# A two-layer decoder trunk: each expert's down product moved behind the next expert's gate/up product

### What does this kernel compute?

```python
def hier_moe(x, w_group, w_router, w_gate, w_up, w_down):      # x: 512 tokens, normalised
    g_sel = argmax(x @ w_group)                                # one of 4 groups
    e_top, e_idx = top_k(e_logits_of_that_group, 2)            # two of its 8 experts
    weight = softmax(e_top) * g_w
    for each expert e of 32, over the rows xblk that chose it:
        hid = silu(xblk @ w_gate[e]) * (xblk @ w_up[e])        # 1024 -> 512
        y   = hid @ w_down[e]                                  # 512 -> 1024
    x = x + sum over a token's two experts of weight * y
```

### Which lines change?

On TensorE down(c) leaves expert c's turn and stands directly behind gate_up(c + 1); the gather becomes one piece of 24 products behind hid_turn. The first expert of a layer has no down product before its own in that place, so it skips it. The last but one and the last put their own down product behind their hid_turn, so the last but one has two. ScalarE's copies follow the same order. SP asks for down weights one expert later: D(c + 2) behind both gate/up halves of expert c + 3, and the last ones behind the loop. The gate/up requests go through a new helper `some_rows`, which names the same bytes as rows of 512.

```diff
@@ -1891,10 +1891,15 @@
         x_slot = at(EW, 2 * NT, 2, CAP)
         x_row_f, x_no_row = at(EW + 1024, 1), at(EW + 1025, 1)
 
+        def some_rows(sp, dst, layer, e, n, a, b):
+
+            h = a // 4
+            src = ins[("moe_w_gate", "moe_w_up")[n]][layer, bass.ds(e, 1), h * 512:(h + 1) * 512].rearrange("e (p j) f -> p e j f", j=4)
+            return sp.dma_start(dst.rearrange("p (e j) f -> p e j f", e=1), src[:, :, a - 4 * h:b - 4 * h])
+
         def one_half(sp, t, layer, e, u, n, h):
 
-            src = ins[("moe_w_gate", "moe_w_up")[n]][layer, bass.ds(e, 1), h * 512:(h + 1) * 512].rearrange("e (p j) f -> p e (j f)", j=4)
-            sp.dma_start(wgu[u][:, n, 4 * h:4 * h + 4].rearrange("p (e j) f -> p e (j f)", e=1), src).then_inc(S(f"{t}_{('wgu', 'wgv')[h]}{u}"), 16)
+            some_rows(sp, wgu[u][:, n, 4 * h:4 * h + 4], layer, e, n, 4 * h, 4 * h + 4).then_inc(S(f"{t}_{('wgu', 'wgv')[h]}{u}"), 16)
 
         def half_weights(sp, t, layer, e, u, h):
 
@@ -1991,17 +1996,10 @@
             dve.wait_ge(S(f"{t}_picked"), c + 1)
             pick_ones(e).then_inc(S(f"{t}_ones"), 1)
 
-        def pick_begin(pe, t, c):
+        def picked(pe, t, c):
             pe.wait_ge(S(f"{t}_ones"), c + 1)
             pe.wait_ge(S(f"{t}_rows"), c + 1)
-            pick_rows(range(2))
-
-        def pick_end(pe, t, c):
-            pick_rows(range(2, 3)).then_inc(S(f"{t}_picked"), 1)
-
-        def picked(pe, t, c):
-            pick_begin(pe, t, c)
-            pick_end(pe, t, c)
+            pick_rows().then_inc(S(f"{t}_picked"), 1)
 
         def rows_out(act, t, c):
             act.wait_ge(S(f"{t}_picked"), c + 2)
@@ -2132,6 +2130,10 @@
                 if u == 0 and isinstance(c, int) and c == 0:
                     sp.wait_ge(S(f"{t}_routed"), past("m_routed") + L + 1)
                     sp.dma_start(wd[2][:, 3, :], down[1][:, 1]).then_inc(S("m_wdq"), 16)
+                else:
+                    next_down(c - 1, (u - 1) % RING)
+
+            def next_down(c, u):
                 sp.wait_ge(S(f"{t}_dn"), c + 2 + L * NE)
                 down_weights(sp, t, L, c + RING, u)
             for u in range(RING):
@@ -2141,6 +2143,7 @@
                     next_weights(it * RING + u, u)
             for u in range(NE - RING * TRIPS):
                 next_weights(RING * (TRIPS - 1) + u, u)
+            next_down(NE - RING - 1, (NE - RING - 1) % RING)
 
             def fetch(done):
                 for i in range(NT):
@@ -2227,22 +2230,24 @@
                 mm.then_inc(S(f"{t}_slots"), 1)
 
             def body(e, c, cu, u, after):
+                opening = isinstance(c, int) and c == L * NE
                 gate_up(pe, t, c, cu, u)
-                if isinstance(c, int) and c == L * NE:
+                if not opening and after >= 1:
+                    down(pe, t, c - 1, cu - (u == 0) + L * (uses((u - 1) % RING) - uses(u)), (u - 1) % RING)
+                if opening:
                     pe.wait_ge(S("m_mid"), NT * (L + 1))
                     pe.wait_ge(S("m_lo"), NT * (L + 1))
                     picked(pe, t, c + 1)
                     slot_names()
                 if after >= 1:
                     x_turn(pe, t, c + 1)
-                if after >= 2:
-                    pick_begin(pe, t, c + 2)
                 hid_turn(pe, t, c)
                 if after >= 2:
-                    pick_end(pe, t, c + 2)
+                    picked(pe, t, c + 2)
+                else:
+                    down(pe, t, c, cu, u)
                 if isinstance(c, int) and c == L * NE + 2:
                     pe.wait_ge(S("m_wdq"), 32 * (L + 1))
-                down(pe, t, c, cu, u)
                 if after == 1:
                     pe.wait_ge(S("m_lones"), past("m_lones") + L + 1)
                     for i in range(NT):
@@ -2293,11 +2298,14 @@
                 silu(act, t, c)
                 if isinstance(c, int) and c == L * NE:
                     rows_out(act, t, c + 1)
+                elif after >= 1:
+                    if isinstance(c, int) and c == L * NE + 1:
+                        act.wait_ge(S(f"{t}_routed"), past("m_routed") + L + 1)
+                    y_out(act, t, c - 1, (u - 1) % RING)
                 if after >= 2:
                     rows_out(act, t, c + 2)
-                if isinstance(c, int) and c == L * NE:
-                    act.wait_ge(S(f"{t}_routed"), past("m_routed") + L + 1)
-                y_out(act, t, c, u)
+                else:
+                    y_out(act, t, c, u)
                 if after == 1:
                     act.wait_ge(S("m_lturn"), past("m_lturn") + L + 1)
                     nc.scalar.activation(last_T, bank[7][:, :], ACT.Copy).then_inc(S("m_lT"), 1)
```

### What does the profiler show before the change?

The page is one execution under the profiler, slowest core; times in us unless marked ns, Lnnn a source line. Parts: engine busy times, 40 slices in busy tenths (PEclk is TensorE's granted clock), DMA queues, the critical chain, the costliest instruction groups (busy, mean ns, idle before and its releaser), DMA issues.

```text
span 1634.6 us, 21323 instructions
## 1 busy us (share of the span) xinstructions
PE 1577.5 (97%) x8068; PEld 738.3 (45%) x8072; DVE 484.7 (30%) x1252; ACT 360.8 (22%) x853; POOL 197.6 (12%) x298
## 2 busy tenths in 40 slices
PE   7999989999999999999799999999999999999995
PEld 4545664543333333333445468855433333333332
DVE  1485851531111111111514125734511111111114
ACT  2354461311111111111200246732111111111110
POOL 2240320000000000000102022420000000000000
PEclk9999999999999999999999999999999999999999
DMA  8620127389999999999933320052899999999997
GB/s 244 258 103 7 54 55 308 124 345 420 423 421 421 422 422 422 422 422 419 353 50 104 142 56 1 2 235 78 345 421 421 421 422 421 422 421 422 422 422 310
DMA packets 118314, 474.21 MB, mean 290 GB/s; under 512 B 40822, under 2 KB 47222, under 8 KB 68333
## 3 DMA queue, kind: packets, MB, share of 16 engines
q1 hardware_dynamic: 110156, 456.98, 69.8%
q10 hardware_dynamic: 3136, 8.40, 1.3%
q0 software_dynamic: 4960, 8.04, 1.3%
HBM read 454.84 MB, written 26.77 MB: 295 GB/s over the span
## 4 chain that ended last, share of the span: by engine, by line
PE 67%; SPq 12%; DMA 4%; DVE 3%; issue 1%; ACT 1%; POOL 0%; DVEq 0%; POOLq 0%
PE bank L1951 19%; SPq L1897 10%; PE bank L1964 9%; PE bank L1543 8%; PE bank L1924 8%; PE bank L597 7%; DMA arena<-in_moe_w_up 3%; PE bank L409 3%; PE bank L444 3%; PE bank L1939 2%; SPq L1906 2%; PE bank L426 2%; PE bank L1957 1%; DVE arena L2476 1%; PE bank L458 1%
## 5 line engine op out<-in xcount | busy, mean ns | idle before, releaser
L1951 PE MATMUL bank<-arena 128*64 128x512 f32 x2048 | 451.4, 592 | 6.3 <-DMA arena<-in_moe_w_up 5.9
L1951 PEld LDWEIGHTS bank<-arena 128*64 128x64 f32 x2048 | 143.6, 137 | 302.1 <-issue 291.0
L1964 PE MATMUL bank<-arena 128*64 128x512 f32 x1024 | 230.6, 592 | 2.1 <-DVE arena L2057 2.1
L2053 DVE TENSOR_TENSOR arena<-arena,bank 128x256 f32<-128x256 f32 x64 | 27.0, 422 | 637.2 <-ACT arena L2043 637.1
L1970 POOL DMA_INDIRECT y_d<-arena,slot_row x62 | 60.7, 979 | 857.9 <-ACT arena L2048 830.7
L1924 PE MATMUL bank<-arena 128*64 128x512 bf16 x1272 | 160.1, 381 | 0.2
L1543 PE MATMUL bank<-arena 128*128 128x512 f32 x320 | 139.1, 593 | 0.8 <-ACT arena L321 0.8
L1964 PEld LDWEIGHTS bank<-arena 128*64 128x64 f32 x1024 | 71.9, 137 | 124.1 <-issue 110.5
L2043 ACT ACTIVATE arena<-bank 128x256 f32<-128x256 f32 x64 | 24.6, 384 | 410.5 <-PE bank L1951 410.5
L597 PE MATMUL bank<-arena 128*128 128x512 f32 x256 | 111.8, 594 | 0.0
L895 PE MATMUL bank<-arena 128*128 128x512 f32 (+1 forms) x288 | 105.3, 525 | 0.0
(11 more groups left out here) (319 smaller groups left out, 1505.0 us busy)
## 6 DMA issues: line engine op xcount, KB each, us to landing
arena<-in_moe_w_gate SPq DMA_DIRECT2D x128, 1024.0 KB, 20.2
arena<-in_moe_w_up SPq DMA_DIRECT2D x128, 1024.0 KB, 23.0
arena<-in_moe_w_down SPq DMA_DIRECT2D x62, 2048.0 KB, 23.3
arena<-in_even_w_in SPq DMA_DIRECT2D x4, 2048.0 KB, 8.4
y_d<-arena ACTq DMA_DIRECT2D x2, 4096.0 KB, 16.8
arena<-y_d SPq DMA_DIRECT2D x8, 1024.0 KB, 9.3
arena<-bias_row_d SPq DMA_DIRECT2D x2, 3584.0 KB, 11.9
arena<-in_odd_w_in SPq DMA_DIRECT2D x3, 2048.0 KB, 14.2
```

The source lines that it names most:

```text
L1951: mm = nc.tensor.matmul(bank[1][fh * CAP:(fh + 1) * CAP, :], xeT[:, j, half * CAP:(half + 1) * CAP], wgu[u][:, :, n, fh * FH:(fh + 1) * FH ...
L1964: mm = nc.tensor.matmul(bank[3][dh * CAP:(dh + 1) * CAP, :], hidT[:, j, fh * CAP:(fh + 1) * CAP], wd[u][:, n, dh * 512:(dh + 1) * 512], st ...
```

### How fast was the old version?

| | us |
|---|---|
| median of 3 runs | 1636.38 |
| lowest and highest | 1635.76, 1638.82 |
| the profiled execution | 1636.7 |
| its span, first to last instruction | 1634.6 |
| TensorE busy in it | 1577.5 |
| VectorE, ScalarE, GpSimd busy | 484.7, 360.8, 197.6 |

### What happened to the run time?

Slower: a run takes 0.79% more time than it did.

The changed kernel takes 1650.1 us (median of 4 runs, 1649.3 to 1651.6), the kernel before in the same comparison 1637.5 (4 runs, 1635.8 to 1638.8): a ratio of 1.0079, 95% interval 1.0061 to 1.0096. The profiled execution took 1650.0 us with a span of 1647.9; the one of before 1636.7 and 1634.6, so the two traces are 13.3 us apart.

What follows compares the result with a forecast made beforehand. The prediction took the weight stream to be the bound (15.2 us an expert against TensorE's 14.24). Two layers of stream 0 plus end 10.6 made +21.2 us, so 1657.6 us from the median 1636.38; 8-in-10 range 1650 to 1666.

Steps and rivals of the forecast that it cites:

- a cheaper tail: End of each layer costing less than forecast; for it the range's lower side was widened from 1653 to 1650 us.
- TensorE's period 14.00: Expert loop: one-piece gather saves 0.24 us, so 14.00 us an expert against 14.24, worth zero on the end.
- The stream starts as before: Loop start: G(4) first half (gate/up weights, expert 4) requested at 345.4, D(3) (down weights, expert 3) at 352.3; end unchanged.
- the rival of the short packets: Weight requests as rows of 512 might become 2 KB packets: +22 us a layer, some 1701 us; chance 0.03.
- D(30) lands at 778.1 and TensorE stands 10.7 us: Loop end: expert 30's down weights land at 778.1; TensorE, free at 767.4, idles 10.7 us before down 30.
- Clock 1.7 us: Down product 30: half clock behind the idle stretch adds 1.7 us, bounds 0 to 3.4.
- Scatter to fetch 7.90 us, kept as before: Behind down 30: from output copy at 783.55 through scatter to the fetch of y, 7.90 us, so 791.45.
- the 790 to 792: Sign of a right forecast: the fetch of y, behind the last scatter, asked for at 790 to 792 us.
- Fetch to the first tile 5.0: Layer end: fetch of y releases VectorE's additions after 5.0 us on an empty queue, at 796.4.
- The last expert's path is covered: Gate/up 31 to last products at 797.8, needed only at 801.7, so covered; alone it would set +9.5 us.
- The likeliest case's own range: Slower by the wait for D(30), chance 0.85: 8.2 to 13.9 us a layer, so 1653 to 1664 us.
- The rival in which the shorter period shows: TensorE bounds the expert loop: -7 us a layer from the gather plus fewer waits, 1619 or so; chance 0.07.

Runs made afterwards that it cites:

- b_gu31_first: Changed kernel with down product 30 and its output copy moved behind gate/up 31, requests unchanged; 1651.7 us, ratio 1.0094.
- a_d30_first: Changed kernel with the request for expert 30's down weights moved ahead of expert 31's gate/up weights; 1640.6 us, ratio 1.0027.
- d_down0_early: Kernel before with the first expert's hidden turn and down product ahead of the x turn and gather; 1642.4 us, ratio 1.0038.
- i_down0_routed: Kernel before with down product 0 directly behind gate/up 0 and VectorE's slot work ahead of the x copy; 1638.4 us, ratio 1.0027.

### Why was the prediction right, and where its sizes were not?

The direction and the main mechanism held; one path that was called covered was not, and several sizes were off. The number was also lucky in part. The forecast was 1657.6 us, and 1650.1 lies only 0.1 us inside the stated range of 1650 to 1666, whose lower end had been widened for a cheaper tail without a term that gave one. The loss was 12.6 us and not 21.2. The stream of weights sets the end: the one request moved gives back 9.5 us, and the period of 13.93 us changes nothing until traffic is halved. By the prediction's own steps:

- *TensorE's period 14.00.* It is 13.93: of the 0.31 saved, the gather gives 0.12 (2.83 to 2.71), less than the 0.24 read off the opening's 2.59, and the other 0.19 lies in the turns and the switches between forms, which were left out. The effect on the end was priced at nothing, and that is what it is. That the part alone would cost 2.8 and 3.1 us a layer was not seen; the prediction did name the down product as cover for SiLU and product.
- *The stream starts as before.* G(4)'s first half was asked for at 343.52, D(3) at 350.39; measured from the loop's start 18.5 and 25.4 us, where 345.4 and 352.3, that is 18.8 and 25.7, were predicted. The requests keep their 8 KB: 110156 packets and 456.98 MB on the weights' queue in both kernels, so the rival of the short packets is out.
- *D(30) lands at 778.1 and TensorE stands 10.7 us.* From the loop's start 451.5 us were predicted and 450.9 measured; the waits are 10.89 and 10.88 us.
- *Clock 1.7 us.* Too small: down 30 took 6.65 and 6.13 in place of 3.65, so 3.0 and 2.5. The clock had fallen at 768, already during the wait, and stood at 0.50 until 781, through nearly the whole product. I had taken the loss of another place, where it was 1.7; the measured values lie in the bounds of 0 to 3.4.
- *Scatter to fetch 7.90 us, kept as before.* This is the term that was off most: it is 3.83 (782.55 to 786.38). The scatter's transfer (issue to landing, last column) is in the kernel before

```profile
y_d<-arena,slot_row POOLq DMA_INDIRECT x1, 6.5
```

and in the changed one

```profile
y_d<-arena,slot_row POOLq DMA_INDIRECT x1, 2.4
```

with 0 GB/s moving beside it. All weights had landed by then; I used the empty queue for the fetch and not for the scatter ahead of it, and gave the term no range. It also puts the fetch at 786.38 and not at the 790 to 792 that was to show the forecast right. The fit of the Trainium skill's page "DMA: Bandwidth & Descriptors" (section "Anatomy of one DMA"), 2.0 us plus bytes over 436 GB/s, gives an estimate of 2.3 us for the 0.13 MB of a scatter: the trace agrees on empty queues (2.4 us), and is 4 us above it under load (6.5 us).
- *Fetch to the first tile 5.0.* The shortest landing is 5.4 us. So this path releases the additions at about 791.8.
- *The last expert's path is covered.* It was not. VectorE's instructions stand in program order, and in it the copy of the hidden rows of expert 31 (791.66) stands ahead of the additions. They start 0.70 us behind it, "issue", with no wait for the fetch. The prediction had asked only when the additions need the last *products* (801.7), not what stands ahead of the additions on their own engine. This sets the +8.5 and +7.8; by the landing of 5.4 us in both layers the scatter's path alone would give about +7.5 and +7.2.

Together: 469.8 us from the loop's start to the additions were predicted (796.4 - 326.56). For layer 0, the stream -0.6, the clock +1.3, the scatter -4.1, the fetch +0.4 make 466.8, and the order on VectorE +1.0: 467.8, which is what the trace has. Twice 10.6 became 8.5 and 7.8. The traces differ by 13.3 and not by 16.3 us because of the clock ahead of the loops. The likeliest case's own range of 1653 to 1664 missed 1650.1: it varied the clock and the fetch, and held the scatter, the term that was furthest off, fixed.

The rival in which the shorter period shows (1619) needed the bound to be TensorE. The halved down weights build that case, and there the change gives 18.9 us. Its condition, that the stream end earlier, was stated rightly, and its price of 14 us for the gather was low because the saving is 0.31 us an expert and not 0.24.

No version here that does the whole work is faster than the kernel before. With its end repaired the changed order ties with the kernel before.

### What carries over to other kernels?

Where a stream of transfers is the bound, a reordering on the compute side is paid by its last items: write down, for the last two or three rounds, what lands when and which engine stands at which instruction, since requests and products seldom turn over together. When an instruction waits, follow all paths behind it and, on the engine that ends the chain, everything that stands ahead in program order; one that is freed shows the next, and an item moved on one engine can land behind another engine's late work. Reuse a transfer's latency only under the load that it was measured in.

### What did the runs show of the hardware?

- An indirect scatter of one expert's output landed 6.5 us after its issue while weights streamed at 422 GB/s, in 2.4 us when nothing else was under way, and in 3.6 us in `b_gu31_first`, where the last weights were still landing. POOL was busy with its issue for 0.97 us each time. Two scatters into the same tensor, the second waiting for the first to land, started 7.6 us apart in `a_d30_first` (769.89 and 777.47).
- TensorE had no work from 765.0 us. Its granted clock fell within 768 to 770 us (0.57) and stood at 0.50, that is at 1.2 of the two levels 1.2 and 2.4 GHz, while it stood idle until 775.9 and through 5 us of the work that followed; at 782 it was back at 1.00. With 44 idle bf16 products in the stretch it stayed at 1.00. The page "TensorE: Matmul & The Clock Gate" of the Trainium skill (section "Part 1: The HAM clock gate") says that the throttled state is the default and activity releases it. The trace agrees: 0.50 in the idle stretch and back at 1.00 behind 5 us of work.
- Shorter idle stretches brought a fall too, and not each time: behind 0.70 us ahead of down product 0 it took 5.35 us in three cases and 3.65 in a fourth (`d_down0_early`, `i_down0_routed`, both layers), and behind 3.26 us in `b_gu31_first` 32 products took 8.57 and 9.60 us and not 7.09.
